# Hybrid layer on 8 cores: own tokens and q weights loaded first, key product after the gate input of branch C, svv weights split in five pieces, down projection three row tiles behind

**Profile.** The page is one execution under the profiler, slowest core; times in us unless marked ns, Lnnn a source line. Parts: engine busy times, 40 slices in busy tenths (PEclk is TensorE's granted clock), DMA queues, the critical chain, the costliest instruction groups (busy, mean ns, idle before and its releaser), DMA issues.

```text
span 270.6 us, 5082 instructions; the slowest of 8 cores (267.6 to 270.6 us)
## 1 busy us (share of the span) xinstructions
PE 255.3 (94%) x2048; PEld 245.9 (91%) x2048; DVE 155.3 (57%) x392; ACT 80.0 (30%) x137; POOL 11.0 (4%) x23
## 2 busy tenths in 40 slices
PE   0699999889999999999999999999999999999994
PEld 0499999889999999999999999999999999999992
DVE  0457426394214761141223348888888888888883
ACT  2227530532311432111111172333234224313410
POOL 0000000521100000000001200000000000000000
PEclk9999999979999999999999999999999999999999
DMA  6999999999997798889999999999999999992002
GB/s 128 265 326 326 326 325 337 266 312 333 337 313 237 191 290 247 288 246 282 297 320 335 325 342 327 306 319 326 329 331 326 339 324 337 310 322 112 0 0 78
DMA packets 18438, 74.95 MB, mean 277 GB/s; under 512 B 1392, under 2 KB 1648, under 8 KB 18160
## 3 DMA queue, kind: packets, MB, share of 16 engines
q1 hardware_dynamic: 18416, 74.64, 86.6%
HBM read 74.11 MB, written 0.52 MB: 276 GB/s over the span
## 4 chain that ended last, share of the span: by engine, by line
PE 81%; DMA 11%; DVE 3%; POOL 2%; ACT 1%; issue 1%; SPq 0%; DVEq 0%; POOLq 0%
PE psum L771 63%; PE psum L929 10%; DMA ring<-in_w_svv 8%; PE psum L823 6%; DMA xt<-in_x 3%; POOL split_lo L380 2%; DVE split_lo L527 1%; ACT split_hi L420 1%; PE psum L837 0%; DVE scratch L758 0%; PE psum L873 0%; DVE scratch L591 0%; PE psum L783 0%; PE psum L885 0%; PE psum L852 0%
## 5 line engine op out<-in xcount | busy, mean ns | idle before, releaser
L771 PEld LDWEIGHTS psum<-scratch,ring 128*128 128x128 f32 x704 | 81.9, 190 | 1.7
L771 PE MATMUL psum<-scratch,ring 128*128 128x130 f32 x704 | 82.2, 274 | 0.0
L771 PE MATMUL psum<-h,ring 128*128 128x130 f32 (+1 forms) x640 | 76.1, 276 | 0.3 <-issue 0.3
L771 PEld LDWEIGHTS psum<-h,ring 128*128 128x128 f32 x640 | 73.8, 191 | 0.7 <-issue 0.4
L527 DVE TENSOR_TENSOR split_lo<-ring,split_hi 128x2048 fp32r<-128x2048 f32 (+1 forms) x13 | 29.2, 2254 | 4.6 <-ACT split_hi L420 4.6
L420 ACT ACTIVATE split_hi<-ring 128x2048 fp32r<-128x2048 f32 (+1 forms) x14 | 25.6, 1838 | 5.8 <-DMA ring<-in_w_svv 5.8
L426 ACT ACTIVATE scratch<-psum,const_sb 128x130 f32<-128x130 f32 x24 | 8.8, 370 | 51.4 <-PE psum L771 51.4
L771 PE MATMUL psum<-ring 128*128 128x130 f32 (+1 forms) x80 | 13.8, 334 | 9.3 <-DMA ring<-in_w_kq 7.9
L696 DVE TENSOR_TENSOR scratch<-psum,scratch 128x130 f32<-128x130 f32 x16 | 4.7, 293 | 30.9 <-PE psum L771 30.4
L510 ACT ACTIVATE parts_hi<-scratch 128x128 fp32r<-128x128 f32 x22 | 6.8, 310 | 52.4 <-DVE scratch L750 52.4
L771 PEld LDWEIGHTS psum<-ring 128*128 128x128 f32 x80 | 11.7, 211 | 10.9 <-DMA ring<-in_w_kq 7.9
(11 more groups left out here) (123 smaller groups left out, 253.8 us busy)
## 6 DMA issues: line engine op xcount, KB each, us to landing
ring<-in_w_up SPq DMA_DIRECT2D x22, 1024.0 KB, 11.1
ring<-in_w_down SPq DMA_DIRECT2D x11, 1024.0 KB, 11.9
ring<-in_w_a SPq DMA_DIRECT2D x6, 1024.0 KB, 18.5
ring<-in_w_ga SPq DMA_DIRECT2D x8, 768.0 KB, 20.1
ring<-in_w_gc SPq DMA_DIRECT2D x8, 768.0 KB, 6.1
ring<-in_w_gb SPq DMA_DIRECT2D x8, 768.0 KB, 6.1
ring<-in_w_out SPq DMA_DIRECT2D x4, 1024.0 KB, 8.9
ring<-in_w_u SPq DMA_DIRECT2D x2, 1024.0 KB, 15.2
```

Source lines behind the costliest of these rows:

```text
L771: mm = pe.matmul(bank(z % 4, width), ring[:, n % RING, at + k * P:at + (k + 1) * P], moving[:, k, first:first + width], start=k == 0, stop ...
```

**Starting point.**

| | before |
|---|---|
| time, median of 3 runs | 273.53 us (272.25 to 293.69) |
| the profiled execution's own time | 272.34 us |
| its span on the slowest core | 270.6 us (all cores 267.6 to 270.6) |
| PE busy | 255.3 us, 94% |
| DVE busy | 155.3 us, 57% |
| ACT busy | 80.0 us, 30% |
| DMA | 74.95 MB, mean 277 GB/s |

**Computes.**

```python
def hybrid_layer(x, ...):          # x: 1 x 1024 x 1024, float32
    h = rmsnorm(x, mix_norm_g)
    z = h @ w_in + b_in
    a_b, a_c, a_h, q, k, v, s_u, s_v, gate = jnp.split(z, SPLIT_POINTS, axis=-1)
    y_a = a_b * causal_dwconv(a_c * a_h, conv_a_w)              # 512 wide, 3 taps
    y_b = sliding_window_attention(q, k, v, q_norm_g, k_norm_g, attn_sink)
    y_c = spatial_gating(gelu(s_u), gelu(s_v), sgu_norm_g, sgu_w, sgu_b)
    proj = jnp.einsum('bsnc,ncd->bsnd', jnp.stack([y_a, y_b, y_c], axis=2), w_branch)
    x = x + jnp.sum(sigmoid(gate) * proj, axis=2) @ w_out
    hf = rmsnorm(x, ffn_norm_g)
    g, val = jnp.split(causal_dwconv(hf @ w_up, conv_f_w), 2, axis=-1)   # w_up: 1024 x 5632
    return x + (silu(g) * val) @ w_down                          # w_down: 2816 x 1024
```

**Modification.** The frame is loaded as two tensors: xo (the own tokens with four ahead of them, 132 of the 256) and xp (the 124 before). The queue brings xo and the q weights first, then xp, u, k and the branch A weights. The q products come first, from xo; norm, h, q and u follow for own tokens only; xp gets its own norm later, and the k product is made from the finished h after u. The queries are normalised before branch A, the keys after its first block. The svv weights come in five pieces of 0.5 MB with a semaphore each; ScalarE makes all high parts after its last read of branch A, VectorE all low parts, two of them ahead of the last block of branch A, and GpSimd none. The svv product takes the contraction as its outermost loop and waits at each step for the piece that the step needs. The down projection runs three row tiles behind, and the last two row tiles run column half by column half.

```diff
-DOWN_LAG = 2
+DOWN_LAG = 3
...
-Z_K, Z_Q, Z_U, Z_A, Z_GA, Z_GC, Z_GB, Z_OUT, Z_UP = 0, 1, 5, 9, 21, 37, 53, 69, 77
+Z_Q, Z_U, Z_K, Z_A, Z_GA, Z_GC, Z_GB, Z_OUT, Z_UP = 0, 4, 8, 9, 21, 37, 53, 69, 77
...
-STREAM = [("kq", i) for i in range(3)] + [("u", i) for i in range(2)] + [("a", i) for i in range(6)]
+STREAM = [("q", 0), ("q", 1), ("u", 0), ("u", 1), ("k", 0)] + [("a", i) for i in range(6)]
...
-POOL_SPLITS = [0]
+SVV_PIECES = 5
...
-        xt = sb("xt", [P, KD, FRAME])
+        xo = sb("xo", [P, KD, WA])
+        xp = sb("xp", [P, KD, TP])
...
+        def piece(i):
+
+            at = i % 2 * BLOCK
+            return slice(i * BLOCK, (i + 1) * BLOCK), ring[:, UNIT["svv", i // 2] % RING, at:at + BLOCK]
...
+                    for j in range(2 * i, min(2 * i + 2, SVV_PIECES)):
+                        cols, at = piece(j)
+                        sp.dma_start(at, w_svv[:, cols]).then_inc(svv_in[j], 16)
+                    return
...
+                sp.dma_start(xo[:, 2 * n:2 * n + 2, :], x_own[n]).then_inc(x_in[n], 16)
+
+            def load_q(j, first, past, done):
+                at = j % 2 * BLOCK
+                sp.dma_start(ring[:, j // 2, at + first:at + past], w_kq[1 + j][:, first:past]).then_inc(done, 16)
 
             load_x(0)
             sp.dma_start(const_sb[:, 0:C_HEADS], const[:, 0:C_HEADS]).then_inc(const_in, 16)
-            sp.dma_start(ring[:, 0, 0:BLOCK], w_kq[0]).then_inc(k_in, 16)
-            for n in range(1, 4):
-                load_x(n)
-            sp.dma_start(ring[:, 0, BLOCK:2 * BLOCK], w_kq[1]).then_inc(unit_in[0], 16)
-            load(1)
+            load_q(0, 0, BLOCK // 2, first_in[0])
+            load_x(1)
+            load_x(2)
+            load_q(0, BLOCK // 2, BLOCK, first_in[1])
+            load_x(3)
+            load_q(1, 0, BLOCK, unit_in[0])
+            load_q(2, 0, BLOCK, first_in[2])
+            load_q(3, 0, BLOCK, unit_in[1])
+            sp.dma_start(xp[:, :, :], x_prev).then_inc(xp_in, 16)
+            load(2)
             sp.dma_start(const_sb[:, C_HEADS:N_CONST], const[:, C_HEADS:N_CONST]).then_inc(heads_in, 16)
-            for n in range(2, len(STREAM)):
+            for n in range(3, len(STREAM)):
...
-            split_unit(UNIT["svv", 0])
...
-            act.activation(rms_x[:, :], bank(5, FRAME), ACT.Sqrt, bias=eps[:, :], scale=1.0 / D).then_inc(x_rooted, 1)
+            act.activation(rms_x[:, TP:FRAME], bank(5, WA), ACT.Sqrt, bias=eps[:, :], scale=1.0 / D).then_inc(x_rooted, 1)
...
+            bias_q(0)
+            act.wait_ge(xp_in, 16)
+            act.activation(xp_sq, xp[:, :, :], ACT.Square).then_inc(x_squared, 1)
+            for j in range(1, 4):
+                bias_q(j)
+            act.wait_ge(q_summed, 1)
+            act.activation(rms_q.rearrange("p (a b) -> p a b", a=2), psum[:, 6:8, 0:2 * W], ACT.Sqrt,
+                           bias=eps[:, :], scale=1.0 / HD).then_inc(q_rooted, 1)
+            act.wait_ge(x_summed, 2)
+            act.activation(rms_x[:, 0:TP], bank(5, TP), ACT.Sqrt, bias=eps[:, :], scale=1.0 / D).then_inc(x_rooted, 1)
             for g in range(SG):
                 read(Z_U + g, u[:, g, :], ACT.Gelu_apprx_tanh, BIAS_OF[Z_U] + g)
+            act.wait_ge(h_ready, KD)
+            act.wait_ge(hp_ready, KD)
+            act.activation(h_hi, h[:, :, :], ACT.Copy).then_inc(h_split, 1)
+            act.wait_ge(z_done, Z_K + 1)
+            act.activation(k_sq, bank(Z_K % 4, FRAME), ACT.Square, bias=bias(Z_K, 0)).then_inc(k_squared, 1)
...
-                if j == KB - 2:
-                    for i in range(SVV_UNITS):
-                        split_unit(UNIT["svv", i])
+                    act.wait_ge(k_summed, 1)
+                    act.activation(rms_k, bank(4, FRAME), ACT.Sqrt, bias=eps[:, :], scale=1.0 / HD).then_inc(k_rooted, 1)
+            for i in range(SVV_PIECES):
+                cols, at = piece(i)
+                act.wait_ge(svv_in[i], 16)
+                act.activation(split_hi[:, cols], at, ACT.Copy).then_inc(split_hi_done, 1)
...
+                dve.tensor_tensor(h[:, k, TP:FRAME], xg[:, k, :], rs_x[:, TP:FRAME], ALU.mult).then_inc(h_ready, 1)
             for j in range(1, 4):
                 scale_product(Z_Q + j, q_raw[:, j * W:(j + 1) * W])
-            dve.wait_ge(h_split, 1)
-            dve.wait_ge(h_ready, KD)
-            dve.tensor_tensor(h_lo, h[:, :, :], h_hi.bitcast(F32), ALU.subtract).then_inc(h_split, 1)
-
-
-            dve.wait_ge(qk_rooted, 1)
-            stepped(dve.reciprocal(rs_k, rms_k))
-
-            dve.wait_ge(made, 4)
-            dve.wait_ge(qk_biased, 1)
-            for to, of in ((slice(0, OWN), slice(OWN, FRAME)), (slice(OWN, FRAME), slice(0, OWN))):
-                dve.scalar_tensor_tensor(out=k_own[:, to], in0=k_raw[:, of], scalar=col(C_KG), in1=rs_k[:, of],
-                                         op0=ALU.mult, op1=ALU.mult).then_inc(k_ready, 1)
+            dve.wait_ge(x_squared, 5)
+            for k in range(1, KD):
+                if k > 1:
+                    dve.wait_ge(x_added, KD + k - 2)
+                dve.tensor_tensor(xp_sq[:, 0, :], xp_sq[:, 0, :], xp_sq[:, k, :], ALU.add).then_inc(x_added, 1)
+            dve.wait_ge(x_rooted, 2)
+            dve.reciprocal(rs_x[:, 0:TP], rms_x[:, 0:TP]).then_inc(x_scale, 1)
+            dve.wait_ge(x_scale, 2)
+            for k in range(KD):
+                dve.scalar_tensor_tensor(out=h[:, k, 0:TP], in0=xp[:, k, :], scalar=col(C_MIX + k), in1=rs_x[:, 0:TP],
+                                         op0=ALU.mult, op1=ALU.mult).then_inc(hp_ready, 1)
...
+            dve.wait_ge(made, 4)
+            for j in range(4):
+                norm_q(j)
+            dve.wait_ge(h_split, 1)
+            dve.wait_ge(h_ready, KD)
+            dve.wait_ge(hp_ready, KD)
+            dve.tensor_tensor(h_lo, h[:, :, :], h_hi.bitcast(F32), ALU.subtract).then_inc(h_split, 1)
             for j in range(KB):
+                if j == KB - 1:
+                    for i in range(2):
+                        split_piece(i)
                 branch_a(j)
-                if j in (1, 2):
-                    norm_q(j - 1)
-                if j == KB - 2:
-                    split_unit(UNIT["svv", 1])
-                    split_unit(UNIT["svv", 2])
-            norm_q(2)
-            norm_q(3)
+                if j == 0:
+                    norm_k()
+            for i in range(2, SVV_PIECES):
+                split_piece(i)
...
-            from_xg(Z_K, FRAME)
+            from_xg(Z_Q)
             pe.wait_ge(made, 1)
             pe.wait_ge(x_added, KD - 1)
-            sums(bank(5, FRAME), ones[:, :], x_sq[:, 0, :]).then_inc(x_summed, 1)
-            for j in range(4):
+            sums(bank(5, WA), ones[:, :], x_sq[:, 0, :]).then_inc(x_summed, 1)
+            for j in range(1, 4):
                 from_xg(Z_Q + j)
+            from_h(Z_U)
+            from_h(Z_U + 1)
             pe.wait_ge(heads_in, 16)
-            pe.wait_ge(qk_squared, 1)
-            sums(bank(4, FRAME), head_ones, k_sq).then_inc(qk_summed, 1)
-            for g in range(SG):
-                from_h(Z_U + g)
-            pe.wait_ge(qk_squared, 5)
+            pe.wait_ge(q_squared, 4)
             sums(bank(6, 2 * W), head_ones, q_sq[:, 0:2 * W])
-            sums(bank(7, 2 * W), head_ones, q_sq[:, 2 * W:4 * W]).then_inc(qk_summed, 1)
+            sums(bank(7, 2 * W), head_ones, q_sq[:, 2 * W:4 * W]).then_inc(q_summed, 1)
+            from_h(Z_U + 2)
+            pe.wait_ge(x_rooted, 1)
+            pe.wait_ge(x_added, 2 * (KD - 1))
+            sums(bank(5, TP), ones[:, :], xp_sq[:, 0, :]).then_inc(x_summed, 1)
+            from_h(Z_U + 3)
+            product(Z_K, h, FRAME, ready=lambda k: (hp_ready, k + 1))
 
             def conv_products(j):
                 from_h(Z_A + 3 * j, WA)
@@ -804,25 +850,26 @@
 
             for j in range(KB):
                 conv_products(j)
+                if j == 0:
+                    pe.wait_ge(k_squared, 1)
+                    sums(bank(4, FRAME), head_ones, k_sq).then_inc(k_summed, 1)
 
 
             pe.wait_ge(h_split, 2)
-            pe.wait_ge(qk_rooted, 2)
-            for grp in range(2):
-                tokens = slice(grp * OWN, (grp + 1) * OWN)
-                for half in range(2):
-                    for k in range(KD):
+            pe.wait_ge(x_rooted, 2)
+            pe.wait_ge(q_rooted, 1)
+            pe.wait_ge(k_rooted, 1)
+            for k in range(KD):
+                pe.wait_ge(split_done, ((k + 1) * SVV - 1) // BLOCK + 1)
+                for grp in range(2):
+                    tokens = slice(grp * OWN, (grp + 1) * OWN)
+                    for half in range(2):
                         cols = slice(k * SVV + half * SVV // 2, k * SVV + (half + 1) * SVV // 2)
-
-                        pe.wait_ge(*split_wait(0))
-                        if cols.stop > 2 * BLOCK:
-                            pe.wait_ge(*split_wait(1))
-                        if cols.stop > 4 * BLOCK:
```

(125 more changed lines are left out.)

57 lines of the change are left out of this document (19 added, 38 removed).

**After the run.** The edit saved 1.2% of the run time.

The changed kernel takes 269.00 us in the median of 4 runs (268.89 to 269.22), the one before 272.89 us in the median of 4 (271.49 to 293.69). Without the 293.69 us the mean before is 272.42 us, the ratio is 0.9876, with a 95% interval from 0.9828 to 0.9923, and the gain is 3.4 us, within 2%; the two medians lie 3.9 us apart. The forecast was 266.6 us.

The account below looks back on a forecast made before the run. TensorE, 94% busy, was taken to bound the kernel, so gains come only where it waits or runs slowly. 2.0 + 1.9 + 2.5 - 0.5 + 0.7 = 6.6 us off 273.5 gives about 266.9, stated as 266.6, between 264.0 and 270.5.

Parts of the forecast that it names:

- The wait of 2.0 us ahead of the svv product: Before the svv product: half-size pieces split on ScalarE and VectorE by near 49.5 us remove TensorE's 2.0 us of idling.
- 1.9 us of slow clock: Inside the svv product: its 96 matmuls take about 14.0 us instead of 15.86, removing 1.9 us.
- The start would give 2.5 us: Kernel start: half of a 3.4 us product and 1.5 us of loading saved, about 1 us waiting for late norm; 2.5 us.
- Mixing would start 0.5 us later: After the svv product: all four groups finish together, so gelu, norm and mixing start later, costing 0.5 us.
- The tail would give 0.7 us: Kernel end: the 0.5 us wait before the last down products goes and the first output half is ready earlier; 0.7 us.
- The way to a slower kernel: Svv product: split pieces pace it at slow clock, 10 us, while the start gives little; about 277 us, slower's chance 0.05.

**Why the prediction was right in direction and 2.4 us too low.**

By the executions at the full clock the kernel became 3.4 us faster, 272.42 to 269.03 us in the mean. The forecast was 266.6 us, a gain of 6.9 us from 273.5, between 264.0 and 270.5; the gain came out at about half. A chance of 0.62 had gone to faster by over 2%, and 0.33 to within 2%, which it was.

The main cause of the gain is the svv product's supply. With only that part of the change (five pieces, all low parts on VectorE, contraction outermost) the kernel took 269.3 us against 271.32, one time each. On the slowest core its svv product started where branch A ended, and ended at 68.1 us, against 71.2 before and 68.3 with the whole change. Within that part, taking the first low part off GpSimd alone gave 1.6 us (270.36 against 271.96 us), on units of 1 MB and in the old loop order.

- **The wait of 2.0 us ahead of the svv product would go: right.** No core of the changed kernel waits for a split. It held with less room than forecast, and so in part by luck: the split was to be done near 49.5 us, but on the slowest core the first high part was begun at 51.0 us, behind ScalarE's last read of branch A, and the first low part was ready at 53.2 us, 0.8 us before the product wanted it. The third was ready 3.5 us into the product.
- **1.9 us of slow clock would go: right for the slowest core.** The 96 matmuls take 14.08 us instead of 15.86, 1.8 us less, at a granted clock of 1.00. Before, two of the eight cores had the slow stretch; the other six took 15.0 to 15.3 us, as they waited 0.6 to 0.9 us inside the product for the next low part.
- **The start would give 2.5 us: wrong, and this is the step that failed.** It gave nothing; on the slowest cores branch A ended 0.9 us later. The terms named for it (half of a 3.4 us product, 1.5 us of loading, less 1 us of waiting) make 2.2 us and not 2.5, but that is not the fault. The key product was counted as halved, because its place in front was taken by a q product of half the width. It was moved, not shortened: u starts 4.7 us earlier in the median of the cores (18.8 for 23.5 us), and between u and the svv product there are now 34.3 us where there were 29.5 and the wait for the split: the key product over 256 tokens, about 3.7 us, its sum of squares, 0.4, a further sum for the tokens before, 0.2, and a wait of 0.4 us for ScalarE's table load and first read of u. TensorE reached u so early that it waited there for weights, 0.8 to 2.6 us by core, though its q matmuls ran slower than before (0.144 us each instead of 0.114). With 1.5 MB of q weights not loaded that wait went and everything behind it moved 1.3 us earlier, on the four cores at the full clock. With the new start alone the kernel took 270.86 and 271.67 us, against 271.32 before. With the svv part in place too, adding the new start took the mean span of the cores at the full clock from 266.7 to 267.4 us.
- **Mixing would start 0.5 us later, as the four groups end together: wrong, it cost nothing.** The mixing begins behind the svv product and 48 matmuls of 5.36 us, as before, and nothing waits there. From the svv product's end to the span's end the changed kernel takes 198.9 us in the median of the cores in either loop order.
- **The tail would give 0.7 us: right.** From the svv product's end to the span's end it is 198.7 us instead of 199.4 on the slowest cores, and with the tail alone put back 0.7 us come back there: all eight cores take 199.5 to 199.8 us then, and 198.8 to 199.0 in the changed kernel.
- **The way to a slower kernel was that pieces pace the product and keep the clock low: it did not happen, and the loop order is why.** With the old order on the same pieces the product took 17.4 to 18.9 us instead of 14.2, and the kernel 273.23 us against 271.96 before. Of all parts put back or added alone, this one moved the time most: the changed kernel takes 269.00 us.

On the slowest cores the forecast's terms 2.0 + 1.9 + 2.5 - 0.5 + 0.7 measured 2.0 + 1.8 - 0.9 + 0 + 0.7 = 3.6 us. The times of the single parts, 2.0 us for the svv part and 0.7 for the tail, leave 0.7 of the 3.4 us open; they come from single executions of each kernel, taken later. By the mean spans of cores at the full clock it is 2.1 + 0.7 = 2.8 us of 3.0 (269.4 to 266.4 us).

**What to carry to other kernels.**

Where operands arrive in pieces, put the loop over the arriving dimension outermost and give every piece all the work that it can feed; the same late pieces cost nothing that way and 3 to 5 us the other way. A product that is moved away from the front is not saved: count the work between the new gate and the next one, and where TensorE comes to a load earlier, ask whether the load is there. Before a gap of 2 us is priced at 2 us, look at the spacing of the matmuls behind it: here, on the slowest core, the slow stretch cost 1.8 us behind a wait of 2.0.

**What the runs showed of the hardware.**

GpSimd and VectorE excluded each other on the operations below, whole instructions long. The kernel with the new start alone, core 2, timeline of both:

```profile
48.90 4.54 POOL L396 TENSOR_TENSOR split_lo<-ring,split_hi 128x2048 fp32r<-128x2048 f32 x1 [47.76 <-ACT split_hi L436]
48.96 4.56 DVE L621 TENSOR_SCALAR y_a<-x,const_sb 128x130 f32<-128x130 f32 x1
...
54.61 3.42 DVE L552 TENSOR_TENSOR split_lo<-ring,split_hi 128x2048 fp32r<-128x2048 f32 x2
```

The tensor_scalar of 130 columns began 0.06 us behind GpSimd's subtraction and lasted until that had ended, 4.56 us instead of the 0.29 that it takes later in the same trace. Core 0 of the kernel before shows it on the low parts:

```profile
50.51 4.51 POOL L380 TENSOR_TENSOR split_lo<-ring,split_hi 128x2048 fp32r<-128x2048 f32 x1 [49.37 <-ACT split_hi L420]
53.19 5.11 DVE L527 TENSOR_TENSOR split_lo<-ring,split_hi 128x2048 fp32r<-128x2048 f32 x2 [4.42 <-ACT split_hi L420]
```

VectorE's two subtractions take 5.11 us beside GpSimd and 3.42 us alone, 1.7 us more, where the overlap is 1.8 us. The Trainium skill, SBUF — State Buffer, section Who interferes with whom, says that the two engines share a pair of ports, that a VectorE instruction which uses both of its pairs and a GpSimd instruction exclude each other, the first holding the pair for its whole length while the other fully blocks, and that a VectorE instruction with two inputs in SBUF contends with a GpSimd instruction that reads SBUF. These rows agree. So giving the first low part to VectorE took away two costs: the operation itself is slow on GpSimd (4.5 us for 2.28), and it held up VectorE's own. The Trainium skill, GPSIMD Engine Reference, section Engine selection, calls GpSimd about twice slower on operations with two inputs; the traces agree, with 4.54 us against the 2.28 that VectorE takes for the same 128x2048.

The same wait does not always bring the slow clock. With the old loop order all eight cores waited 2.0 to 2.1 us at the same place; in the stretch from 56 to 62 us the granted clock was 0.72 on five of them and 1.00 on three:

```profile
56.00:62.00 6.00, 5.44 (x24) 4.79 (x25) 3.14 (x4) 0.00 (x0) 0.31 (x1) 0.72 0.99 330
```

```profile
56.00:62.00 6.00, 4.82 (x29) 4.32 (x30) 3.46 (x4) 0.24 (x1) 0.31 (x1) 1.00 0.98 344
```

The first is core 5, whose product took 18.5 us, the second core 6 with 17.4. On the five the 320-wide matmuls start 0.27 us apart for a while (the lower level, 1.2 GHz), on the three 0.15 us apart (the upper, 2.4 GHz) wherever they do not wait. The Trainium skill, TensorE: Matmul & The Clock Gate, section What's actually happening, says that the number of slow matmuls varies from run to run, as the monitor of the array's activity runs free of the kernel; eight cores with one wait and two outcomes agree with it.
